# Pair loads, shared buffers and paced gathers in the expert mix of a decoder trunk

### What does this kernel compute?

```python
def block(xb):
    q = (xb @ w_q).reshape(tb, PEER_HEADS, 2, PEER_DHALF)
    ...
    ids = ids.reshape(tb, PEER_HEADS * PEER_TOPK)
    hid = jnp.einsum('td,ted->te', xb, u_tab[ids], preferred_element_type=jnp.float32)
    act = (gate * jax.nn.gelu(hid, approximate=False)).astype(xb.dtype)
    return jnp.einsum('te,ted->td', act, v_tab[ids])
```

### What was edited?

- v is laid out on the host as 64 pairs of blocks, so that one transfer brings two blocks (1024 KB); hidden values and gates are also read two blocks at a time. Each of the three has a ring of 3 pairs.
- The buffers of the raw u blocks (3) and gathered u rows (3) are one tensor, `tail`, that outlives the front stage. Its first four tiles become v pairs 1 and 2, its last two the first two v row tiles.
- The loads of the first v pairs and of the first two v row gathers are issued in the front stage as those buffers come free.
- The other gathers wait for the progress of the v blocks as well as for a free buffer; their ring is 11 in place of 12.

```diff
-        self.raw = [s.sb(f"block{i}", [P, KC, P]) for i in range(self.RING)]
+        self.raw = [raw[:, i, :].rearrange("p (k n) -> p k n", n=P) for i in range(self.RING)]
...
-        self.rows = [s.sb(f"u_rows{i}", [P, D]) for i in range(self.RING)]
+        self.rows = [rows[:, i, :] for i in range(self.RING)]
...
 class MixRows:
-    RING = 12
-    def __init__(self, nc, s, v_tab, ids, weight, acc):
+    RING, EARLY = 11, 2
+    BEGIN, LATE = 1, 9
+    def __init__(self, nc, s, v_tab, ids, weight, acc, rows):
         self.nc, self.v_tab, self.ids, self.weight, self.acc = nc, v_tab, ids, weight, acc
-        self.rows = [s.sb(f"v_rows{i}", [P, D]) for i in range(self.RING)]
+        self.rows = [rows[:, i, :] for i in range(self.EARLY)]
         self.fetched = [s.sem(f"v_fetched{i}") for i in range(self.RING)]
         self.used = s.sem("used")
+    def widen(self, s):
+        self.rows += [s.sb(f"v_rows{i}", [P, D])[:] for i in range(self.EARLY, self.RING)]
     def fetch(self, pool, i):
+        self.nc.gpsimd.indirect_dma_start(self.rows[i % self.RING], None, self.v_tab,
+                                          bass.IndirectOffsetOnAxis(ap=self.ids[:, i:i + 1], axis=0)).then_inc(self.fetched[i % self.RING], 16)
+    def fetch_in_turn(self, pool, i, v_low):
+        pool.wait_ge(v_low, max(1, i - min(self.BEGIN + i // 8, self.LATE)))
         if i >= self.RING:
             pool.wait_ge(self.used, i - self.RING + 1)
-        self.nc.gpsimd.indirect_dma_start(self.rows[i % self.RING][:], None, self.v_tab,
-                                          bass.IndirectOffsetOnAxis(ap=self.ids[:, i:i + 1], axis=0)).then_inc(self.fetched[i % self.RING], 16)
+        self.fetch(pool, i)
...
-    AHEAD, RING_V, RING_G, RING_E = 2, 6, 4, 4
-    def __init__(self, nc, s, spare, v_tab, gates, early):
-        self.nc, self.gates, self.early = nc, gates, early
-        self.v_v = v_tab.rearrange("(b p) d -> b p d", p=P)
-        cut = lambda at, n, width: [spare[:, at + i * width:at + (i + 1) * width] for i in range(n)]
-        self.v = cut(0, self.AHEAD, D)
-        self.ge = cut(self.AHEAD * D, self.AHEAD, DENSE)
-        self.g = [ap.rearrange("p (a s n) -> p a s n", s=KEPT, a=1) for ap in cut(self.AHEAD * (D + DENSE), self.RING_G, KEPT * GRID)]
-        self.load_v = [s.sem(f"load_v{i}") for i in range(self.RING_V)]
-        self.load_g = [s.sem(f"load_g{i}") for i in range(self.RING_G)]
-        self.load_e = [s.sem(f"load_e{i}") for i in range(self.RING_E)]
+    PAIR, RING = 2, 3
+    def __init__(self, nc, s, spare, tail, vp_tab, gates, early):
+        self.nc, self.gates, self.early, self.vp_tab = nc, gates, early, vp_tab
+        two, at, cuts = self.PAIR, 0, {}
+        for name, n, width in (("v", 1, D), ("ge", 1, DENSE), ("g", 2, KEPT * GRID)):
+            cuts[name] = [spare[:, at + i * two * width:at + (i + 1) * two * width].rearrange("p (b n) -> p b n", b=two) for i in range(n)]
+            at += n * two * width
+        self.v, self.ge, self.g = cuts["v"] + [tail[:, 0:2, :], tail[:, 2:4, :]], cuts["ge"], cuts["g"]
...
-    def load_gates(self, sp, m):
-        if m >= self.RING_G:
-            sp.wait_ge(self.gated, m - self.RING_G + 1)
-        if m % PIECE == 0:
-            sp.wait_ge(self.stored[m // PIECE], 16 * KEPT)
-        sp.dma_start(self.g[m % self.RING_G], self.gates[:, m:m + 1, :, :]).then_inc(self.load_g[m % self.RING_G], 16)
-    def load_values(self, sp, m):
-        if m >= self.RING_V:
-            sp.wait_ge(self.v_low, m - self.RING_V + 1)
-        sp.dma_start(self.v[m % self.RING_V], self.v_v[m]).then_inc(self.load_v[m % self.RING_V], 16)
-    def load_early(self, sp, m):
-        if m >= self.RING_E:
-            sp.wait_ge(self.act_low, m - self.RING_E + 1)
-        sp.dma_start(self.ge[m % self.RING_E], self.early[m]).then_inc(self.load_e[m % self.RING_E], 16)
-def peer_front(nc, c, name, h, w_q, keysT_in, u_tab, uT_tab, turns, yard, spare, ids, gate, weight, gates, early):
+        two = self.PAIR
+        self.ge += [s.sb(f"ge{i}", [P, two, DENSE])[:] for i in range(len(self.ge), self.RING)]
+        self.g += [s.sb(f"g{i}", [P, two, KEPT * GRID])[:] for i in range(len(self.g), self.RING)]
+    def arrivals(self, m):
+        return 16 * (m // self.PAIR // self.RING + 1)
+    def place(self, m):
+        return m // self.PAIR % self.RING, m % self.PAIR
+    def load_gates(self, sp, j):
+        if j >= self.RING:
+            sp.wait_ge(self.gated, self.PAIR * (j - self.RING + 1))
+        if self.PAIR * j % PIECE == 0:
+            sp.wait_ge(self.stored[self.PAIR * j // PIECE], 16 * KEPT)
+        sp.dma_start(self.g[j % self.RING], self.gates[:, self.PAIR * j:self.PAIR * (j + 1), :]).then_inc(self.load_g[j % self.RING], 16)
+    def load_values(self, sp, j):
+        if j >= self.RING:
+            sp.wait_ge(self.v_low, self.PAIR * (j - self.RING + 1))
+        sp.dma_start(self.v[j % self.RING], self.vp_tab[j]).then_inc(self.load_v[j % self.RING], 16)
+    def load_early(self, sp, j):
+        if j >= self.RING:
+            sp.wait_ge(self.act_low, self.PAIR * (j - self.RING + 1))
+        sp.dma_start(self.ge[j % self.RING], self.early[j]).then_inc(self.load_e[j % self.RING], 16)
...
+    def value(self, m):
+        slot, half = self.place(m)
+        return self.v[slot][:, half, :]
...
                 sp.wait_ge(spread, GRIDS * BATCHES)
                 for b in range(2):
                     sp.wait_ge(kept[b], 16)
-                for m in range(turns.RING_G):
-                    turns.load_gates(sp, m)
-                for m in range(turns.AHEAD):
-                    turns.load_early(sp, m)
-                    turns.load_values(sp, m)
+                turns.load_gates(sp, 0)
+                turns.load_early(sp, 0)
+                turns.load_values(sp, 0)
+                sp.wait_ge(blocks.u_low, NKEYS - 1)
+                turns.load_values(sp, 1)
+                turns.load_gates(sp, 1)
+                sp.wait_ge(blocks.u_low, NKEYS)
+                sp.wait_ge(dots.dotted, STEPS)
+                turns.load_values(sp, 2)
...
                 for i in range(STEPS):
                     dots.fetch(pool, i)
+                pool.wait_ge(dots.dotted, STEPS)
+                for i in range(mixes.EARLY):
+                    mixes.fetch(pool, i)
...
-                for m in range(AHEAD, NKEYS + turns.RING_V):
-                    if turns.RING_G <= m < NKEYS:
-                        turns.load_gates(sp, m)
-                    if m < NKEYS:
-                        turns.load_early(sp, m)
-                        turns.load_values(sp, m)
+                for j in range(1, NKEYS // turns.PAIR):
+                    if j >= 2:
+                        turns.load_gates(sp, j)
+                    turns.load_early(sp, j)
+                    if j >= turns.RING:
+                        turns.load_values(sp, j)
             @block.gpsimd
             def _(pool):
-                for i in range(STEPS):
-                    mixes.fetch(pool, i)
+                for i in range(mixes.EARLY, STEPS):
+                    mixes.fetch_in_turn(pool, i, turns.v_low)
...
-        turns = Turns(nc, s, spare, v_tab, gates, early)
-        peer_front(nc, c, f"{name}f", h, w_q, keysT, u_tab, uT_tab, turns, yard[:], spare, ids[:], gate[:], weight, gates, early)
-        peer_experts(nc, c, f"{name}e", h, turns, yard[:], v_tab, ids, weight)
+        tail = s.sb("tail", [P, Blocks.RING + DotRows.RING, D])
+        turns = Turns(nc, s, spare, tail, vp_tab, gates, early)
+        mixes = MixRows(nc, s, v_tab, ids, weight, h[:, TT - 1, :], tail[:, 4:, :])
...
-    gates = nc.dram_tensor("gates", [P, NKEYS, KEPT, GRID], F32).ap()
-    early = nc.dram_tensor("early", [NKEYS, P, DENSE], F32).ap()
+    gates = nc.dram_tensor("gates", [P, NKEYS, KEPT * GRID], F32).ap()
+    early = nc.dram_tensor("early", [NKEYS // 2, P, 2, DENSE], F32).ap()
...
+    vp = _np.ascontiguousarray(v[0].reshape(NKEYS // 2, 2, P, D).transpose(0, 2, 1, 3))
```

More of the change, by code:

```diff
@@ L1887, in load @@
             self.await_low(sp, r - self.RING)
-        raw = self.raw[r % self.RING][:]
+        raw = self.raw[r % self.RING]
         if r < SETS:
@@ L1898, in split_high @@
             act.wait_ge(self.made, r - self.RING + 1)
-        self.nc.scalar.copy(self.rows(self.high[r % self.RING][:]), self.rows(self.raw[r % self.RING][:])).then_inc(self.high_ready, 1)
+        self.nc.scalar.copy(self.rows(self.high[r % self.RING][:]), self.rows(self.raw[r % self.RING])).then_inc(self.high_ready, 1)
     def split_set_low(self, pool, r):
@@ L1903, in split_set_low @@
         at = r % self.RING
-        self.nc.gpsimd.tensor_tensor(self.rows(self.low[at][:]), self.rows(self.raw[at][:]), self.rows(self.high[at][:]).bitcast(F32),
+        self.nc.gpsimd.tensor_tensor(self.rows(self.low[at][:]), self.rows(self.raw[at]), self.rows(self.high[at][:]).bitcast(F32),
                                      ALU.subtract).then_inc(self.set_low, 1)
```

(53 more changed lines are left out.)

29 lines of the change are left out of this document (16 added, 13 removed).

### What did one profiled run look like?

One profiled execution on the slowest core, in us unless ns is written; L12 is line 12 of the kernel. 1 busy time (PEld: TensorE's weight loads), 2 busy tenths in 40 slices (PEclk: granted clock), 3 DMA queues, 4 the chain that ended last, 5 costly groups with the idle time before them and its releaser, 6 DMA issues. The chain is left out here.

```text
span 2366.1 us, 29857 instructions; the slowest of 8 cores (2331.4 to 2366.1 us)
## 1 busy us (share of the span) xinstructions
PE 2072.5 (88%) x10899; PEld 1762.4 (74%) x10899; DVE 1546.9 (65%) x3344; ACT 815.3 (34%) x1473; POOL 592.6 (25%) x412
## 2 busy tenths in 40 slices
PE   6999688878898999999999969999999976986775
PEld 5877488878788999999999957777777764565332
DVE  3540755543589987688688548787787874436854
ACT  2223233332223564465366323333333332310000
POOL 2441100013320132133023334342233401002440
PEclk8999899989899999999999989999999997965898
DMA  4330000011424789989988999999999948047996
GB/s 126 89 89 19 2 1 1 1 53 38 116 80 139 245 289 283 287 282 297 292 280 290 294 283 314 321 312 323 321 312 326 324 146 273 6 125 274 335 334 233
DMA packets 227713, 482.35 MB, mean 204 GB/s; under 512 B 19152, under 2 KB 149680, under 8 KB 219120
## 3 DMA queue, kind: packets, MB, share of 16 engines
q1 hardware_dynamic: 129488, 235.57, 31.5%
q0 software_dynamic: 46224, 201.87, 26.1%
q10 hardware_dynamic: 51856, 43.00, 5.9%
HBM read 436.07 MB, written 44.30 MB: 203 GB/s over the span
## 5 line engine op out<-in xcount | busy, mean ns | idle before, releaser
L1921 PE MATMUL p0f_block_ps<-p0f_hTh,p0f_block_h 128*128 128x384 f32 (+1 forms) x1152 | 404.0, 351 | 28.9 <-DVE p0f_block_l L1910 11.6
L1921 PE MATMUL p0f_block_ps<-p0f_hTl,p0f_block_h 128*128 128x384 f32 (+1 forms) x1152 | 395.6, 343 | 0.0
L1921 PE MATMUL p0f_block_ps<-p0f_hTh,p0f_block_l 128*128 128x384 f32 (+1 forms) x1152 | 395.5, 343 | 0.0
L1965 POOL DMA_INDIRECT p0e_v_rows<-in_v_dram,p0h_ids x128 | 195.9, 1530 | 345.6 <-DVE trunk_h L1973 324.5
L1941 POOL DMA_INDIRECT p0f_u_rows<-in_u_dram,p0h_ids x128 | 155.1, 1212 | 502.9 <-DVE p0f_u_rows L1948 423.4
L2314 PE MATMUL p0e_ops<-p0e_vh,p0e_acth 128*128 128x512 f32 x768 | 242.1, 397 | 39.7 <-DVE p0e_actl L2344 39.4
L1921 PEld LDWEIGHTS p0f_block_ps<-p0f_hTh,p0f_block_h 128*128 128x128 f32 x1152 | 219.3, 190 | 39.9 <-issue 20.5
L2314 PE MATMUL p0e_ops<-p0e_vl,p0e_acth 128*128 128x512 f32 x768 | 238.9, 392 | 0.0
L2314 PE MATMUL p0e_ops<-p0e_vh,p0e_actl 128*128 128x512 f32 x768 | 238.3, 392 | 0.0
L1921 PEld LDWEIGHTS p0f_block_ps<-p0f_hTh,p0f_block_l 128*128 128x128 f32 x1152 | 218.6, 190 | 5.2
L1921 PEld LDWEIGHTS p0f_block_ps<-p0f_hTl,p0f_block_h 128*128 128x128 f32 x1152 | 218.9, 190 | 4.6
(11 more groups left out here) (506 smaller groups left out, 3778.8 us busy)
## 6 DMA issues: line engine op xcount, KB each, us to landing
p0f_block<-in_uT_dram SPq DMA_DIRECT2D x128, 512.0 KB
p0e_v<-in_v_dram SPq DMA_DIRECT2D x84, 512.0 KB
early<-p0f_gel ACTq DMA_DIRECT2D x128, 192.0 KB
p0h_spare<-in_v_dram SPq DMA_DIRECT2D x44, 512.0 KB
gdnp_raw<-in_a_w_in_dram SPq DMA_DIRECT2D x16, 1024.0 KB, 6.0
gates<-p0h_yard ACTq DMA_DIRECT2D x32, 512.0 KB, 8.5
p0h_spare<-gates SPq DMA_DIRECT2D x128, 128.0 KB
p0h_spare<-early SPq DMA_DIRECT2D x64, 192.0 KB
```

The lines of the kernel that those rows point to most:

```text
L1921: last = self.nc.tensor.matmul(self.bank[r % 2][:, 0:cols], w[:, k, :], x[:, k, 0:cols], start=(k == 0 and m == 0), stop=(k == KC - 1 and ...
L1965: self.nc.gpsimd.indirect_dma_start(self.rows[i % self.RING][:], None, self.v_tab, bass.IndirectOffsetOnAxis(ap=self.ids[:, i:i + 1], axis ...
```

### How fast was the old version?

| | |
|---|---|
| timed runs, us | 2530.35, 2528.36, 2390.93 |
| profiled execution, us | 2367.82 |
| its span on the slowest core, us | 2366.1 (cores 2331.4 to 2366.1) |
| granted TensorE clock, mean of each core | 0.932 to 0.94 |
| busy on the slowest core, us | PE 2072.5, VectorE 1546.9, ScalarE 815.3, GpSimd 592.6 |
| moved by DMA over the span | 482.35 MB, 204 GB/s |

### Faster or slower?

Faster: a run takes 0.73% less time than it did.

The changed kernel took 2373.03 us in the median of 6 runs (2370.19 to 2421.46), the kernel before 2391.57 us of 6 (2382.74 to 2530.35), run side by side. The ratio is 0.9927 with a 95% interval of 0.9904 to 0.9949: 0.7% faster, about 17 us. The profiled execution of the changed kernel took 2377.22 us (its slowest core 2375.5 us).

What follows compares the result with a forecast made beforehand. Transfers were taken to bound the stage with v. Pairing, handover and stall sum to 13 to 16 us off 2367.82 us profiled and 2390.93 us fastest timed, about 2353 and 2376; expected 2365 us, between 2335 and 2390.

Steps and rivals of the forecast that it cites:

- pairing: Reads of two blocks at once in the stage with v: wider packets hardly raise the rate, gain 2 to 4 us.
- the handover: Last u blocks to first v steps: DMA idle 29% of 30 us, about 9 us to gain by earlier loads.
- the stall: 1370 to 1440 us: TensorE loses 21.5 us; pacing the gathers wins only 2 to 3 us of that.
- What bounds the stage: Steps with v, 1440 to 1900 us: transfers bound them, 4.30 us a step against 4.13 us of matmuls.
- Gathers too late: Stage with v: paced gathers land late, stage grows 50 us, kernel takes 2430 us; slower by over 2% given 5%.

Runs made afterwards that it cites:

- the second set: Kernel before, changed kernel, pairs only and pairs for v alone, run together on one chip; changed against before: ratio 0.9932, medians 2381.93 and 2392.23 us.

### Why was the prediction right on the whole, and where it was not?

Main cause of the measured 0.7%: the 128 steps with v (the stage with v) are bound by their transfers, and reading two blocks at once makes the same bytes in fewer packets, each of which costs the DMA engines 8 to 9 ns beside its bytes. On one chip the rate in the steady part of that stage rose from 315.4 to 323.7 GB/s, packets in 400 us falling from 52.7 to 33.8 thousand. With the pair reads alone, and neither early loads nor pacing, the rate was 323.3 GB/s, the stage with v 11.3 us shorter, and 9.5 of the 12.3 us between the first u and the last v matmul were gained. With the hidden values and gates alone put back to single reads the kernel took as long as before (1.0003, interval 0.9977 to 1.0028). The timed runs say the same less sharply: the ratio of the pair reads alone was 0.9976, with an interval (0.9942 to 1.001) that holds 1; in the mean span of the cores they gained 8.2 us of the 11.7 us of the whole change.

**The outcome held, in part by luck.** Forecast were a gain of 13 to 16 us and 2365 us (2335 to 2390), within 2%; measured were about 17 us, a median of 2373.03 us and a ratio of 0.9927. But pairing was priced at a fifth to a third of what it brought, and the handover with the stall behind it, priced at 11 to 12 us, brought about 3 us net. The two errors cancelled in the sum.

**What bounds the stage: right.** The prediction set 4.13 us of matmuls against 4.30 us of transfers for each block and called the stage transfer-bound. In the changed kernel the DMA engines stay at a share of 0.98, TensorE still idles 17.2 of 460 us, and when the rate rose by 2.5% with pair reads alone, the stage became 2.0% shorter.

**Pairing, 2 to 4 us: the term that was mis-sized.** It measured 11.3 us in the stage with v, 9.5 us net. The prediction argued that two queues moved 1.71 and 1.68 MB per per cent of share, though one had packets of 3.6 KB and the other of 2.0 KB, so that width hardly mattered. That sets gathers against plain loads, and the two differ in more than width: a 4096 B packet took 203 ns in the mean as part of a gather and 179 ns in a plain load, which hid the cost of the many short packets of the other queue. The like comparison is of one queue with itself. Before, the queue of the plain loads took 60.7% of the engines' time for 77.97 MB, changed 58.6% for 78.57 MB: from 1.28 to 1.34 MB per per cent in 400 us, 4% more. Worked out from the rates of these two kernels: a step moves 1.376 MB, which is 4.36 us at 315.4 GB/s and 4.25 us at 323.7, and 128 steps come to 14 us less. The packets' own times give nearly the same: one of 2048, 3072 or 8192 B took 8 to 9 ns less in the median than two of half its length, and 4 B packets took 9 ns; at 9 ns for each of 432 packets saved in a pair of steps, an estimate of 15.6 us in all. The Trainium skill (DMA: Bandwidth & Descriptors, "Why small descriptors are slow (HBM only)") names a fixed overhead of about three cycles for each packet and 32 bytes of metadata for each operation; the runs agree in that a cost for each packet is there, and measure it at rows of 1 to 8 KB. On another chip, kernels with pair reads ran at 328.6 and 329.4 GB/s and kernels with single reads at 321.7 and 322.0, 2 to 2.4% apart.

**Transfer time idle at the handover, about 9 us: there, but little of it was filled.** In the 20 us ahead of the first product with v the DMA engines were idle for 11.9 us with pair reads alone and still for 8.5 us in the changed kernel, which is 3.4 us less (mean over the cores). The early loads are 3.15 MB, 9.6 us at 329 GB/s. Between a kernel with pairs and early loads and one with pairs and pacing the stage with v differed by 10.2 us, but what lies ahead of it by 5.7 us the other way (the u stage 3.7 us longer, the gap before the first product with v 2.0 us), so 4.4 us were left. Beside the pair reads alone, early loads and pacing together shortened the stage with v by 8.0 us and lengthened what is ahead of it by 5.3 us (u stage 3.0, gap 2.3), a net 2.8 us. Where all blocks were read singly, adding early loads to pacing gained nothing in the profiles (1322.4 against 1322.1 us). The reading that the last u blocks and the stores of hidden values lose time to the early loads, with which they share the engines, fits these numbers and was not shown by itself.

**The stall of the first 70 us, 2 to 3 us of 21.5: right in kind.** The prediction held that what is won there must mostly be given back, since the bytes put off come later in a full stage. TensorE's idle time between 20 and 60 us of the stage with v did fall, from 12.1 to 0.6 us, and the mean granted clock of the two halves of that stretch rose from 0.86 and 0.89 to 1.00 and 0.99. Worked out from the matmuls done in the first 80 us of that stage, 341 in the changed kernel and 278 with pair reads alone, the change was 63 matmuls ahead, 14.5 us at 0.230 us each, and 8.0 us ahead at its end: 6.5 us were given back. Pacing and early loads were not parted in this, so how much of it is the pacing's stays open. The Trainium skill (TensorE: Matmul & The Clock Gate, Part 1) says that idle time returns the array to its half-rate state; the granted clock in the starved stretches agrees. In a transfer-bound stage the clock won back is no time of its own.

**Gathers too late, 50 us: did not come.** With the pacing taken out of the changed kernel the rate was 329.4 GB/s against 328.6 in a kernel with it. VectorE's waits for the gathered rows stayed small: 3.1 us before the 128 mixes in the slowest core of the changed kernel, 4.8 us before those of the kernel before. Whether the pacing costs a few us or brings some was not settled: the kernel without it and the whole change were never profiled side by side.

### What carries over to other kernels?

In a stage whose DMA engines are at 98% of their time, count the packets: here each cost 8 to 9 ns beside its bytes, for rows of 1 KB as for rows of 4 KB, so doubling the rows of three streams gave 2.6% of rate with no byte saved. The share is largest where rows are short. To cost it, compare packets of one kind at two lengths, not two queues of different kinds. Prefetch into a neighbouring stage moved 3.15 MB ahead here, worth 9.6 us of transfers, but filled only 3.4 of 11.9 idle us and left 2.8 us net, so count it by the idle time that it fills and not by its bytes; and a stall removed at the start of a transfer-bound stage is in part only lent.

### What did the runs show of the hardware that was not expected?

- The time of a DMA packet was, in the median, 46 ns for 1024 B, 65 for 1536, 84 for 2048, 121 for 3072, 159 for 4096 and 309 for 8192, and 9 ns for the 4 B that end a transfer: about 9 ns plus 37.5 ns a KB (a line through these points, worked out from the second set).
- The same kernel reached different steady rates at nearly equal DMA share (0.98 to 0.99): the kernel before 321.9 GB/s in one profile and 315.4 GB/s in a later one. Its stage with v took 563.5 and 573.5 us accordingly. Kernels with single blocks reached 322 GB/s on a chip other than that of the later profile. The Trainium skill (HBM Reference, "Specifications (TRN2)") gives about 358 GB/s as the share of a core. In the stage with v no kernel had a mean over its cores above 329.4 GB/s; the highest slices of the page of the kernel before, in the second layer, show 334 and 335 GB/s.
- In the u stage, 300 to 600 us after its start, the rate of a core was 280 to 294 GB/s in the kernel before, with stores mixed in, at a DMA share of 0.92 to 0.95: lower than in the stage with v by more than the share is. No run here tells why.
